# Two half copies of kept cache rows between the raw weight loads, in place of one whole copy behind them

## The chip, the cores and the metric

The kernel runs on one core of one Trainium2 chip. The metric is the device time of one execution in microseconds (us), the median of several runs. TensorE does the matmuls (PE in the profile, its weight loads PEld), VectorE is DVE, ScalarE is ACT, GpSimd is POOL, SyncE is SP. SP computes nothing here: it only waits and issues DMAs.

## What is computed

One inference step of one decoder layer, for a prompt of 512 tokens and 8 sampled tokens, 520 columns in all, in float32. In short:

```python
u = rms_norm(h, g_pre)
z = einsum('bsd,de->bse', u, w_in)                 # 2048 x 22528 weights
qa, ka, va, za, qr, kr, vr, zr, ga, gb = split(z)
# A: dilated window attention, three groups with windows 128, 512, 2048
full = concatenate([buf, stack([k_g, v_g])])       # cache rows, then the new row
new_win.append(full[:, S:])                        # sampled tokens: the cache moved up by one row
# B: retention, with a state for each sampled token
merged = sigmoid(ga) * (ya @ w_a_out) + sigmoid(gb) * (yr @ w_r_out)
h = h + rms_norm(merged @ w_o, g_post)
h = h + sigmoid(h @ w_ple_gate) * (p @ w_ple_proj)
```

The line with `new_win` is the one that matters. For each of the 8 sampled tokens and each of the three groups, the output cache is the input cache without its first row and with one new row at its end. The kept rows are therefore a plain copy from device memory to device memory, 168 pieces of about 1 MB in all, and nothing in the layer reads them afterwards.

## The kernel before

**Weights.** All projections run as 121 "pairs"; nearly every pair makes two blocks of 128 output columns. A pair's float32 weights come into `raw` in pieces of 512 KB, with one DMA each (`load`, line 538). ACT rounds a piece to the matmul type (`hi`, line 1094), DVE takes the rest that rounding left off (`lo`, line 1601), and TensorE multiplies with both parts (lines 593 and 598).

**Strassen pairs.** 97 of the 121 pairs (mode "S") use seven products in place of eight. They need sums and differences of the four pieces, which DVE forms in place: line 1611 needs the second load, lines 1597 and 1613 need the third, line 1616 the fourth. The loads come in the order (0,1), (0,0), (1,0), (1,1), and I call them first to fourth. Line 1597 stands on DVE three products ahead of the one in which TensorE needs it. In the same place DVE also evicts finished results of the pair before (line 1690), and TensorE turns some of these by a matmul with the identity (line 729), so an eviction that comes late can hold TensorE.

**Stages.** Pairs run in this order: 8 heads of attention with five pairs each (q0 q1, k0 k1, q2 k2, v0 v1, v2 z), 8 heads of retention with four pairs each, 16 gate pairs, 8 pairs of `w_a_out` (mode "A", two loads each), 8 of `w_r_out`, 8 of `w_o`, one of `w_ple_proj`, 8 of `w_ple_gate` (the first two of mode "Q", with two loads of 1 MB each).

**SP's order.** SP walks over the pairs once. For each it issues the pair's loads; before each load it waits until DVE is done with the piece that lay in the slot before (`read_until`, on `s_wready`). Behind the pair's last load it issues the pair's copies of kept rows (`keep_rows`, line 493): one in 72 pairs, two in 48, none in the pair of `w_ple_proj`, 168 in all of about 1 MB. All of these are DMAs of SP's one queue. In two places SP also waits for something else and loads other tensors (lines 545 to 554); there the pair's copies stand behind these waits. At the end SP waits for all copies (line 567).

**POOL's queue.** GpSimd issues its own DMAs on a queue of its own: stores of results, and for each attention head three loads of strided cache keys with a broadcast of the query (lines 2360 and 2361), in retention the states of the sampled tokens (lines 2400 and 2403) and cache values (line 2392). Both queues run on the same 16 DMA engines.

Of the kernel before, what the change touches and what calls it, by code (L numbers as in the profile page):

```python
# [13 lines left out]
P = 128  # L14
# [4 lines left out]
NS = 8  # L19
# [88 lines left out]
def build(nc, x_prompt, x_sample, cache0, cache1, cache2, state, p_prompt, p_sample, g_pre, w_in, g_ret,  # L108
# [48 lines left out]
    ATT, RET = 0, 5 * H  # L157
    GATE = RET + 4 * H
    WA = GATE + KD
    WR, WO, PL = WA + KD // 2, WA + KD, WA + KD + KD // 2  # L160
# [31 lines left out]
    part = stack.enter_context(nc.sbuf_tensor("partial_sums", [P, 3, HC], F32))  # L192
# [227 lines left out]
    def chunk(p, half, m):  # L420
        return raw[:, half, :, slot_of(p, half, m), :]
# [17 lines left out]
    def unit(p, half, m):  # L439
        return 2 * half + slot_of(p, half, m)  # L440

    def halves_loaded(p):

        if p.mode[0] == "A":
            return [(OPS[p.mode][0][0], m) for m in range(2)]
        if p.mode == "Q":
            return [(0, 0), (1, 0)]
        if p.mode == "S":
            return [(0, 1), (0, 0), (1, 0), (1, 1)]
        return [(half, m) for half in range(2) for m in range(2)]  # L450
# [31 lines left out]
            last_read[unit(p, *half_m)] = p.first + n  # L482


    def keep_rows(e, g, b, c):
        rows_kept = WIN[g] - 1
        chunk = {0: 1, 1: 4, 2: 16}[g]
        n = rows_kept * ROW // chunk
        src = caches[g][0].rearrange("b r k h d -> (b r k h d)")
        dst = wins[g][0].rearrange("b r k h d -> (b r k h d)")  # L490
        at = b * (WIN[g] * ROW) + c * n
        inner = n // P
        e.dma_start(dst[at:at + n].rearrange("(p m n) -> p m n", p=16, n=inner),
                    src[at + ROW:at + ROW + n].rearrange("(p m n) -> p m n", p=16, n=inner)).then_inc(s_copy, 16)
    N_COPIES = NS * (16 + 4 + 1)

    PLAIN_SLOT = (1, 2, 0)

# [15 lines left out]
    @block.sync  # L514
    def _(sp):
        sp.dma_start(ident[:], c_ident).then_inc(s_ident, 16)
        sp.dma_start(xs_nat[0:NS, :], x_sample[:, 0, :]).then_inc(s_xload[4], 16)
        for tb in range(TB):
            sp.dma_start(x_nat[tb], x_prompt[0, tb * P:(tb + 1) * P, :]).then_inc(s_xload[tb], 16)
        sp.wait_ge(s_begun, 1)  # L520

        def load(p, half, m):

            u = unit(p, half, m)
            if read_until[p.nth, u] >= 0:
                sp.wait_ge(s_wready, read_until[p.nth, u] + 1)
            if p.mode == "P":
                rows = w_proj[0][m * P:(m + 1) * P, half * 8 * P:(half + 1) * 8 * P]
                sp.dma_start(raw[:, half, :, m, :], rows.rearrange("p (n c) -> p n c", c=P)).then_inc(s_wload[u], 16)
                return  # L530
            if p.mode == "Q":
                r0 = ((p.nth - WG) * 2 + half) * 4 * P
                sp.dma_start(raw[:, half].rearrange("p (k a) m c -> p k (a m c)", a=2),
                             p.w[0][r0:r0 + 4 * P, 0:4 * P].rearrange("(k p) c -> p k c", p=P)).then_inc(s_wload[u], 16)
                return
            r0 = 0 if p.w is w_a else half * 8 * P
            rows = p.w[0][r0:r0 + 8 * P].rearrange("(k p) c -> p k c", p=P)
            sp.dma_start(chunk(p, half, m), rows[:, :, p.cols[m]:p.cols[m] + P]).then_inc(s_wload[u], 16)

        to_copy = iter([(g, b, c) for g in (2, 1, 0) for b in range(NS) for c in range((1, 4, 16)[g])])  # L540
        for p in pairs:
            for half_m in halves_loaded(p):
                load(p, *half_m)
            q = p.nth
            if q == WA - 3:
                sp.wait_ge(s_svfree, 1 + NS)
                sp.wait_ge(s_ytfree, H + 1)
                sp.wait_ge(s_stfree, H + 1)
                for n in range(H):
                    sp.dma_start(M[:, n, 0:T], y_scr[n]).then_inc(s_yin[n], 16)  # L550
            if q == WO + 3:
                sp.wait_ge(s_comb, 3 * 8)
                sp.dma_start(p_nat, p_prompt[0, 0].rearrange("(t p) c -> p t c", p=P)).then_inc(s_xload[5], 16)
                sp.dma_start(ps_nat[0:NS, :], p_sample[0, :, 0, :]).then_inc(s_xload[5], 16)
            if q < RET:
                copies = 2 if q % 5 == 3 else 1
            elif q < GATE or WA <= q < WR:
                copies = 1
            elif q == PL:
                copies = 0  # L560
            else:
                copies = 2
            for n in range(copies):
                keep_rows(sp, *next(to_copy))
        assert next(to_copy, None) is None

        sp.wait_ge(s_copy, 16 * N_COPIES)
        sp.wait_ge(s_osrow, 1)
        sp.dma_start(y_sample.rearrange("b o (q c) -> (b o) q c", q=4), osr[0:NS, :, 0:T]).then_inc(s_osst, 16)
        sp.wait_ge(s_osst, 16)  # L570
# [2021 lines left out]
def declare(nc, inputs):  # L2592

    arrays, args = {}, []
    for name, a in [(n, inputs[n]) for n in _INS] + list(constants().items()):
        a = np.ascontiguousarray(a)
        arrays[f"in_{name}"] = a
        args.append(nc.dram_tensor(f"in_{name}", a.shape, mybir.dt.from_np(a.dtype), kind="ExternalInput").ap())
    for i, shape in enumerate(_OUTS):
        args.append(nc.dram_tensor(f"out_{i}", shape, F32, kind="ExternalOutput").ap())  # L2600
    build(nc, *args)
    return arrays
# [10 lines left out]
```

## Time and profile before

| what | us |
|---|---|
| median of 3 runs (2748.03 to 2749.78) | 2748.04 |
| the profiled execution | 2748.8 |
| its span, from the first to the last instruction | 2747.0 |
| TensorE busy in it | 2696.4 |
| DVE busy | 2104.6 |
| ACT busy | 1276.1 |

The profiled execution took 1.8 us more than its span and lies 0.8 us above the median. A row of a timeline gives the start, the length, the engine, the line, the operation and what it writes and reads; in square brackets stands how long the engine had been idle before it, and what ended that. A DMA's row on SP tells only when it was issued; the view of DMA issues tells how long after that it landed.

### The profile page before, as it was taken

Reading aid. Unit: us, or ns where it says so; the run is one execution under the profiler, and the core shown is the slowest. Engines: PE = TensorE matmul, PEld = TensorE weight load, DVE = VectorE, ACT = ScalarE, POOL = GpSimd, SP = SyncE. Lnnn points to the kernel's source line nnn. Section 1 sums busy time; section 2 is a strip of 40 time slices with the busy share of each in tenths; the row PEclk is TensorE's granted clock in tenths of the full one; section 3 lists DMA queues with packets and bytes.
Section 4 is the critical chain, followed back from the end, with each engine's and each line's share of the span. In section 5 each row is a group of like instructions: output and inputs, shape, how many; then the busy total and the mean of one; then the engine's idle time right before and its main releaser. Section 6 shows DMA issues by size and latency. Waiting matters only on the chain.

```text
span 2747.0 us, 53576 instructions
## 1 busy us (share of the span) xinstructions
PE 2696.4 (98%) x21918; PEld 2659.8 (97%) x21918; DVE 2104.6 (77%) x2734; ACT 1276.1 (46%) x1890; POOL 350.6 (13%) x514
## 2 busy tenths in 40 slices
PE   8999999999999999999999999999999999999999
PEld 7999999999999999999999999999999999999998
DVE  7878778788787877788788888888775588887632
ACT  5445454454544535445444445544543244545322
POOL 2010000101001001222222122120001100002200
PEclk9999999999999999999999999999999999999999
DMA  8466656666666655666666676787678767566654
GB/s 268 135 187 182 197 180 195 186 182 201 178 195 191 182 179 182 192 211 218 204 213 209 197 219 207 220 277 260 223 274 295 252 196 225 190 231 211 202 163 139
DMA packets 550604, 566.52 MB, mean 206 GB/s; under 512 B 39424, under 2 KB 511296, under 8 KB 547152
## 3 DMA queue, kind: packets, MB, share of 16 engines
q1 hardware_dynamic: 488360, 428.39, 48.8%
q0 software_dynamic: 41008, 134.57, 16.1%
q10 hardware_dynamic: 20992, 0.13, 0.5%
q8 instruction: 174, 2.85, 0.4%
q14 instruction: 70, 0.57, 0.1%
HBM read 510.95 MB, written 228.23 MB: 269 GB/s over the span
## 4 chain that ended last, share of the span: by engine, by line
PE 74%; DVE 11%; DVEq 4%; issue 3%; DMA 3%; ACT 3%; ACTq 1%; SPq 0%; POOL 0%
PE acc L593 35%; PE acc L598 17%; PE acc L610 8%; PE acc L616 4%; DVE weights L1601 4%; DMA raw_weights<-in_w_in 3%; ACT weights L1094 1%; DVEq L1717 1%; PE aux L830 1%; PE aux L844 1%; DVE stage_buffers L1690 1%; PE aux L854 1%; PE aux L729 1%; DVE raw_weights L1613 1%; PE acc L1005 1%
## 5 line engine op out<-in xcount | busy, mean ns | idle before, releaser
L1094 ACT ACTIVATE weights<-raw_weights 128x1024 fp32r<-128x1024 f32 x759 | 803.5, 1060 | 1275.2 <-PE acc L593 458.4
L1601 DVE TENSOR_TENSOR weights<-raw_weights,weights 128x1024 fp32r<-128x1024 f32 x759 | 929.9, 1229 | 511.0 <-ACT weights L1094 387.1
L593 PE MATMUL acc<-moving,weights 128*128 128x260 f32 x6208 | 820.8, 285 | 0.6 <-DVE stage_buffers L1689 0.6
L593 PEld LDWEIGHTS acc<-moving,weights 128*128 128x128 f32 x6208 | 774.0, 189 | 2.2 <-DVE stage_buffers L1689 0.8
L593 PE MATMUL acc<-combined_moving,weights 128*128 128x260 f32 x4656 | 618.4, 285 | 4.4 <-DVE stage_buffers L1690 4.3
L593 PEld LDWEIGHTS acc<-combined_moving,weights 128*128 128x128 f32 x4656 | 581.4, 189 | 7.6 <-DVE stage_buffers L1690 5.0
L598 PE MATMUL acc<-moving,weights 128*128 128x260 f32 x3104 | 434.7, 282 | 0.0
L598 PEld LDWEIGHTS acc<-moving,weights 128*128 128x128 f32 x3104 | 398.2, 188 | 0.0
L598 PE MATMUL acc<-combined_moving,weights 128*128 128x260 f32 x2328 | 327.0, 283 | 0.0
L598 PEld LDWEIGHTS acc<-combined_moving,weights 128*128 128x128 f32 x2328 | 299.6, 189 | 0.0
L610 PE MATMUL acc<-moving,weights 128*128 128x260 f32 x2048 | 259.3, 284 | 1.4 <-DVE stage_buffers L1690 0.7
L610 PEld LDWEIGHTS acc<-moving,weights 128*128 128x128 f32 x2048 | 250.2, 188 | 2.8 <-DVE stage_buffers L1690 0.9
L1690 DVE SCALAR_TENSOR_TENSOR stage_buffers<-acc,partial_sums 128x260 f32<-128x260 f32 (+1 forms) x388 | 181.9, 469 | 34.1 <-PE acc L598 22.9
L1597 DVE TENSOR_TENSOR raw_weights<-raw_weights 128x1024 f32<-128x1024 f32 x97 | 118.2, 1218 | 24.8 <-DMA raw_weights<-in_w_in 22.8
L616 PE MATMUL acc<-moving,weights 128*128 128x260 f32 x1024 | 133.5, 282 | 0.0
L616 PEld LDWEIGHTS acc<-moving,weights 128*128 128x128 f32 x1024 | 127.6, 188 | 0.0
L1611 DVE TENSOR_TENSOR raw_weights<-raw_weights 128x1024 f32<-128x1024 f32 x97 | 118.2, 1219 | 5.6 <-DMA raw_weights<-in_w_in 5.6
L1613 DVE TENSOR_TENSOR raw_weights<-raw_weights 128x1024 f32<-128x1024 f32 x97 | 118.2, 1219 | 0.0
L1616 DVE TENSOR_TENSOR raw_weights<-raw_weights 128x1024 f32<-128x1024 f32 x97 | 118.2, 1219 | 0.0
L2335 POOL DMA_DIRECT2D out<-stage_buffers x56 | 37.5, 669 | 598.9 <-ACTq L1173 536.3
L1164 ACT ACTIVATE partial_sums<-acc 128x260 f32<-128x260 f32 x291 | 107.6, 370 | 1.2 <-DVE stage_buffers L1690 0.4
L2410 POOL DMA_DIRECT2D out<-stage_buffers x64 | 46.2, 725 | 342.9 <-DVEq L1997 285.1
(279 smaller groups left out, 2097.8 us busy)
## 6 DMA issues: line engine op xcount, KB each, us to landing
raw_weights<-in_w_in SPq DMA_DIRECT2D x352, 512.0 KB, 4.7
out<-in_cache_win SPq DMA_DIRECT2D x128, 1023.5 KB, 8.2
out<-in_cache_win SPq DMA_DIRECT2D x32, 1022.0 KB, 8.1
out<-stage_buffers POOLq DMA_DIRECT2D x104, 256.0 KB, 3.2
stage_buffers<-in_cache_win POOLq DMA_DIRECT2D x48, 512.0 KB, 7.1
stage_buffers<-in_state_ret POOLq DMA_DIRECT2D x64, 256.0 KB, 4.2
raw_weights<-in_w_r_out SPq DMA_DIRECT2D x32, 512.0 KB, 4.4
raw_weights<-in_w_o SPq DMA_DIRECT2D x32, 512.0 KB, 4.2
```

The costliest lines, as they stand in the source:

```text
L593: mm = pe.matmul(out, W[:, g % AHEAD, 0, kk, :], mov(up, kk), start=(start and kk == 0 and up == 0), stop=False, skip_group_check=True)
L598: mm = pe.matmul(out, W[:, g % AHEAD, 1, kk, :], mov(0, kk), start=False, stop=(stop and kk == EIGHT - 1), skip_group_check=True)
L610: mm = pe.matmul(acc[:, m, half, 0:HC], W[:, g % AHEAD, 0, kk, :], moving(first, half)(up, kk), start=(start and kk == 0 and up == 0), sto ...
L616: mm = pe.matmul(acc[:, m, half, 0:HC], W[:, g % AHEAD, 1, kk, :], moving(first, half)(0, kk), start=False, stop=(stop and kk == EIGHT - 1 ...
L1094: act.activation(slot(g, W[:, g % AHEAD, 0]), source(g), ACT.Copy).then_inc(s_whi, 1)
L1164: act.activation(part[:, i, :], acc[:, m, 1, 0:HC], ACT.Copy, scale=scale_of(p)).then_inc(s_read, 1)
L1597: dve.tensor_tensor(chunk(p, 0, 0), chunk(p, 0, 0), chunk(p, 1, 0), ALU.add).then_inc(s_sum, 1)
L1601: dve.tensor_tensor(slot(g, W[:, g % AHEAD, 1]), source(g), slot(g, W[:, g % AHEAD, 0]).bitcast(F32), ALU.subtract).then_inc(s_wready, 1)
L1611: dve.tensor_tensor(first, first, other, ALU.subtract).then_inc(s_sum, 1)
L1613: dve.tensor_tensor(first, chunk(p, 1, 0), first, ALU.subtract).then_inc(s_sum, 1)
L1616: dve.tensor_tensor(first, chunk(p, 1, 1), first, ALU.subtract).then_inc(s_sum, 1)
L1690: return dve.scalar_tensor_tensor(out=out, in0=bank, scalar=scale, in1=other_part, op0=ALU.mult, op1=ALU.add)
```

## The change

Each copy is cut into two of half its size. The halves go behind the loads of a pair instead of behind the last of them. With one copy in a pair of four loads, one half goes behind the second load and one behind the fourth. With two copies (four halves), one half goes behind each load. A pair of mode "A" with one copy has a half behind each of its two loads; a pair of mode "Q" with two copies has two halves behind each of its two loads. Loads, waits, bytes and the order of the rows copied stay as they are. In the two places where SP also waits for something else, the pair's copies now come ahead of that wait.

```diff
-    def keep_rows(e, g, b, c):
+    def keep_rows(e, g, b, c, part):
         rows_kept = WIN[g] - 1
         chunk = {0: 1, 1: 4, 2: 16}[g]
         n = rows_kept * ROW // chunk
...
         at = b * (WIN[g] * ROW) + c * n
-        inner = n // P
+        n = n // 2
+        at = at + part * n
+        inner = n // 64
         e.dma_start(dst[at:at + n].rearrange("(p m n) -> p m n", p=16, n=inner),
                     src[at + ROW:at + ROW + n].rearrange("(p m n) -> p m n", p=16, n=inner)).then_inc(s_copy, 16)
-    N_COPIES = NS * (16 + 4 + 1)
+    N_COPIES = 2 * NS * (16 + 4 + 1)
...
-        to_copy = iter([(g, b, c) for g in (2, 1, 0) for b in range(NS) for c in range((1, 4, 16)[g])])
+        to_copy = iter([(g, b, c, part) for g in (2, 1, 0) for b in range(NS) for c in range((1, 4, 16)[g])
+                        for part in range(2)])
         for p in pairs:
-            for half_m in halves_loaded(p):
+            q = p.nth
+            if q < RET:
+                copies = 2 if q % 5 == 3 else 1
+            elif q < GATE or WA <= q < WR:
+                copies = 1
+            elif q == PL:
+                copies = 0
+            else:
+                copies = 2
+            units = halves_loaded(p)
+            for n, half_m in enumerate(units):
                 load(p, *half_m)
-            q = p.nth
+                due = copies * (n + 1) * 2 // len(units) - copies * n * 2 // len(units)
+                for c in range(due):
+                    keep_rows(sp, *next(to_copy))
             if q == WA - 3:
                 sp.wait_ge(s_svfree, 1 + NS)
...
-            if q < RET:
-                copies = 2 if q % 5 == 3 else 1
-            elif q < GATE or WA <= q < WR:
-                copies = 1
-            elif q == PL:
-                copies = 0
-            else:
-                copies = 2
-            for n in range(copies):
-                keep_rows(sp, *next(to_copy))
         assert next(to_copy, None) is None
```

## Rows read from the trace of the kernel before

**Rows 1.** The page: busy us of each engine, and the chain that ended last.

```profile
PE 2696.4 (98%) x21918; PEld 2659.8 (97%) x21918; DVE 2104.6 (77%) x2734; ACT 1276.1 (46%) x1890; POOL 350.6 (13%) x514
PE 74%; DVE 11%; DVEq 4%; issue 3%; DMA 3%; ACT 3%; ACTq 1%; SPq 0%; POOL 0%
```

**Rows 2.** Who waited for whom: waiter, ended by, us in total, times, longest us.

```profile
DVE raw_weights L1597 <- DMA raw_weights<-in_w_in: 22.8, 12, 3.3
...
DVE raw_weights L1611 <- DMA raw_weights<-in_w_in: 5.6, 3, 4.2
```

**Rows 3.** The same view for TensorE alone.

```profile
PE aux L729 <- DVEq L1717: 8.2, 13, 1.7
...
PE acc L593 <- DVE stage_buffers L1690: 4.3, 2, 2.8
```

**Rows 4.** The same view for SP's queue.

```profile
SPq L538 <- DVE weights L1601: 2262.4, 436, 20.9
...
SPq L568 <- ACTq L1581: 38.0, 1, 38.0
```

**Rows 5.** Two copies issued one after the other, stage of w_r_out: timeline of SP, landing.

```profile
2256.51 0.59 SPq L493 DMA_DIRECT2D out<-in_cache_win  x1
...
out<-in_cache_win SPq DMA_DIRECT2D x1, 1022.0 KB, 7.2
...
2257.14 0.59 SPq L493 DMA_DIRECT2D out<-in_cache_win  x1
...
out<-in_cache_win SPq DMA_DIRECT2D x1, 1022.0 KB, 9.4
```

**Rows 6.** Two loads issued one after the other, same stage: timeline of SP, landing.

```profile
2201.98 0.37 SPq L538 DMA_DIRECT2D raw_weights<-in_w_r_out  x1
...
raw_weights<-in_w_r_out SPq DMA_DIRECT2D x1, 512.0 KB, 4.3
...
2202.40 0.73 SPq L538 DMA_DIRECT2D raw_weights<-in_w_r_out  x1
...
raw_weights<-in_w_r_out SPq DMA_DIRECT2D x1, 512.0 KB, 5.6
```

**Rows 7.** An attention pair of q2 k2: loads two and three, POOL's key load, DVE, TensorE.

```profile
750.86 0.37 SPq L538 DMA_DIRECT2D raw_weights<-in_w_in  x1
...
753.74 0.90 POOL L2360 DMA_DIRECT2D stage_buffers<-in_cache_win  x1 [3.92 <-DVE sample_keep L1854]
...
754.43 8.99 DMA raw_weights<-in_w_in
...
763.44 1.23 DVE L1597 TENSOR_TENSOR raw_weights<-raw_weights 128x1024 f32<-128x1024 f32 x1 [3.07 <-DMA raw_weights<-in_w_in]
...
767.38 0.66 PE L729 MATMUL aux<-ident,stage_buffers 128*128 128x128 f32 x4 [1.55 <-DVEq L1717]
```

**Rows 8.** The same pair one head later: DVE's wait for the third load, TensorE's wait.

```profile
877.08 1.23 DVE L1597 TENSOR_TENSOR raw_weights<-raw_weights 128x1024 f32<-128x1024 f32 x1 [1.76 <-DMA raw_weights<-in_w_in]
...
881.02 0.66 PE L729 MATMUL aux<-ident,stage_buffers 128*128 128x128 f32 x4 [0.23 <-DVEq L1717]
```

**Rows 9.** A pair of v2 z: second and third load issued, the third's landing, DVE's use.

```profile
457.86 0.37 SPq L538 DMA_DIRECT2D raw_weights<-in_w_in  x1
...
459.60 0.37 SPq L538 DMA_DIRECT2D raw_weights<-in_w_in  x1
...
raw_weights<-in_w_in SPq DMA_DIRECT2D x1, 512.0 KB, 5.7
...
466.38 1.22 DVE L1597 TENSOR_TENSOR raw_weights<-raw_weights 128x1024 f32<-128x1024 f32 x1
```

**Rows 10.** Gate stage: DVE's and TensorE's waits around the late loads.

```profile
1825.32 0.63 PE L914 MATMUL aux<-ident,stage_buffers 128*128 128x128 f32 x4 [1.28 <-DVE sample_keep L2002]
...
1834.55 1.23 DVE L1611 TENSOR_TENSOR raw_weights<-raw_weights 128x1024 f32<-128x1024 f32 x1 [4.21 <-DMA raw_weights<-in_w_in]
...
1840.23 3.10 PE L593 MATMUL acc<-combined_moving,weights 128*128 128x260 f32 x13 [2.75 <-DVE stage_buffers L1690]
```

## The prediction

> **What bounds the kernel.** I read the page first. TensorE is busy in 2696.4 us of the span of 2747.0 and makes up 74% of the chain that ended last [rows 1]. So 50.6 us of TensorE's idle time is all that any change of transfers can ever give back, start and end of the program included. DMAs make up 3% of the chain, some 82 us, but that counts a load's whole flight, most of which passes while TensorE works. The views of waits tell what is really lost. DVE waited for a load at line 1597 (the third load) 12 times for 22.8 us, at line 1611 (the second) 3 times for 5.6 us [rows 2]. There are 97 Strassen pairs, so in 85 of them the third load was there in time. Of this waiting TensorE sees less. Its waits for DVE that can come of late loads are 8.2 us at line 729 and 4.3 us at line 593 [rows 3].
>
> Eight of the 12 waits at line 1597 fall in one kind of pair, q2 k2 (and its like at the head of retention), once a head. [Rows 7] show how: POOL issues a key load at 753.74, SP the third load at 754.43, and the two queues share the DMA engines, so that the load takes 8.99 us. DVE waits 3.07 us, and TensorE, at line 729, 1.55 us. One head later DVE waits 1.76 us and TensorE 0.23 us [rows 8]. So about 1.5 us of a late third load is covered (3.07 - 1.55 = 1.52; 1.76 - 0.23 = 1.53), and the rest reaches TensorE one for one. The other four waits lie in the gate stage, where TensorE lost 1.28 and 2.75 us [rows 10].
>
> **The change, part by part.** Time moves only if a load that is late already comes later or earlier, or if one that comes in time loses all its cover.
>
> *What a half costs the queue.* SP's DMAs follow each other in one queue. Two whole copies issued at 2256.51 and 2257.14 land after 7.2 and 9.4 us, that is 2257.14 + 9.4 - 2256.51 - 7.2 = 2.8 us apart [rows 5]: a copy holds the queue for 2.8 us, and a half, by its bytes, for 1.4 us. Two loads land 2202.40 + 5.6 - 2201.98 - 4.3 = 1.7 us apart [rows 6]; a load of the half's size is the upper bound of a half's stay, 1.7 us, and 0 the lower. I take 1.4 us, because a copy is nearer in kind.
>
> *168 more issues on SP.* One takes 0.59 us [rows 5], 99 us in all. SP stands 2262.4 us waiting for DVE before its loads [rows 4], so this hides; if that cover is gone, a load is issued up to 0.6 us later. No wait is added. Where the copies are moved ahead of SP's two other waits, nothing changes, since neither has an entry among SP's waits. At the end SP waits 38.0 us for the last output rows [rows 4], not for copies.
>
> *The half behind the second load.* It now stands in the queue ahead of the third load, which has the least cover. Behind a second load issued g us earlier, the third load loses 1.7 + 1.4 - g us, at most 1.4. A pair of v2 z has one of the tightest third loads that still come in time. There g = 459.60 - 457.86 = 1.74 us, so that 1.4 us is lost; the load lands after 5.7 us, at 465.30, and line 1597 takes it at 466.38, 1.1 us later [rows 9]. What 1.4 us leave over is 0.3 us of waiting on DVE, and the 1.5 us of cover found above hides that. Only the 12 pairs that wait already can pass it on. I put the other 85 at 0, with 2 us as the upper bound.
>
> *The eight q2 k2 pairs.* Here g = 754.43 - 750.86 = 3.57 us [rows 7], more than 1.7 + 1.4 = 3.1 us: load and half are through before the third load comes. But POOL's key load comes 2.88 us behind the second load, and may meet the last 0.2 us of the half. Nothing else of this pair's traffic is new. Bounds: 0 and the whole half, 8 x 1.4 = 11.2 us. I take 0.25 us each, 2 us, nearest to the row's own overlap of 0.2.
>
> *The gate stage.* These pairs have a half behind every load. Three of the four late pairs reach TensorE or nearly do. If each loses 1.4 us, that is 4.2 us. Against this, the halves that were queued up behind the fourth load now leave earlier, POOL's stores and state loads meet shorter copies, and the crowd that made the second load late by 4.21 us [rows 10] may dissolve: at best both of TensorE's waits go, 1.28 + 2.75 = 4.0 us. I take +1 us, a little on the side of the loss.
>
> *The half behind the first, and behind the fourth load.* Behind the first load the queue empties before SP may issue the second. Behind the fourth one half stands in place of one or two whole copies, so the next pair's first load comes sooner; no row of DVE or ACT waits for it in a Strassen pair, so 0. In the "Q" pairs the first load of the next pair has one MB ahead in place of two, which can bring ACT its weights sooner; TensorE's waits [rows 3] have no entry of that stage that goes back to a load, so 0 again.
>
> *Sum.* 2 + 1 = +3 us on a profiled execution of 2748.8 us, a span of 2747.0 us and 1.8 us around it, and that lies 0.8 us above the median. On the median: 2748.0 + 3 = 2751.0 us.
>
> **A rule that speaks against it.** A half's stay came out as 1.4 to 1.7 us [rows 5, 6], so a DMA of half the size holds the queue for little more than half the time. The Trainium skill, page "DMA: Bandwidth & Descriptors", section "Rules for kernel authors", asks for DMAs of 1 MiB and more for bandwidth, and its section on the anatomy of one DMA gives each a fixed cost of about 2.0 us. By that page 168 more DMAs would cost an estimated 336 us if the fixed part held the queue; the landings 2.8 and 1.7 us apart speak against this [rows 5, 6].
>
> **The rivals.** *(B) The third load pays the half in full.* The place is the q2 k2 pairs: if the half is still on the engines when POOL's key load arrives, half, keys and third load share them, and the load lands later by the half's whole 1.4 us, of which no cover is left. Price 11.2 us, and 4.2 us in the gate stage: 2748.0 + 15.4 = 2763 us. It decides from 0.7 us per pair on (8 x 0.7 = 5.6 us). For it: these loads are late every head, so each further delay counts at once. Against it: g of 3.57 us.
>
> *(C) A half holds the queue like a DMA with a fixed part of its own.* Its stay is then that of a load, 1.7 us or more, in the same 11 places: 11 x 1.7 = 19 us, 2767 us. The page named above would make it more. For it: a load of the half's bytes does hold it for 1.7 us; against it: g again.
>
> *(D) The gate stage comes free.* The waits of 1.28 and 2.75 us go, and the q2 k2 pairs gain a little from an emptier queue: 2748 - 4 = 2744 us, and 2741 us if 3 of their some 7 us go too. Against it: nothing in [rows 7] waits for a copy.
>
> *(E) It is not quite what it says.* In the 48 pairs with two copies a half stands behind every load, so the fourth load has two halves ahead. It lands well before line 1616, which waits for no DMA ([rows 2] hold all of DVE's waits for loads). This costs nothing.
>
> **How the numbers follow.** A measurement of this kernel tells about 0.2% from no change, 5.5 us: the same is 2742.5 to 2753.5 us. My forecast, 2744 to 2753 us, has 0.58, all of it the same. B has 0.27 and C 0.05, both slower. D has 0.10, of which 0.04 stays the same and 0.06 is faster. That gives faster 0.06, same 0.62, slower 0.32. The range goes from D's 2744 to B's 2763; outside lie C, D's far end and the upper end of B, under 0.2 together.
>
> **What would show it.** Right: 336 copy issues of half the size; DVE's waits at line 1597 in number up to some 20 but with a sum under 35 us; TensorE's wait at line 729 near 8 to 11 us; third loads in ordinary pairs landing 1.0 to 1.4 us later than before. Wrong: line 729 or 593 waiting 10 us more (B), landings of third loads later by 2 us and more (C), or the two waits of [rows 10] gone (D). My forecast would be wrong as a whole if SP's issues were held up by the longer row of DMAs, so that loads were issued later, which SP's own row of issues would show.

## The result, and the profile after

| | before | after |
|---|---|---|
| median (20 runs each) | 2749.25 us | 2753.83 us |
| lowest to highest | 2743.66 to 2752.64 us | 2750.32 to 2760.18 us |
| profiled execution, its span | 2748.80 us, 2747.0 us | 2750.61 us, 2748.8 us |

The ratio is 1.0018, interval [1.0011, 1.0025]: 4.6 us between the medians, a small loss, right at the 0.2% that a measurement of this kernel tells from no change. The forecast was 3 us, and no change. The runs after are also spread wider, upwards above all. The profiled execution of after is one of the quick ones, 3.2 us under its median, so it shows less than the whole loss; a second look at the same kernel, further down, caught a worse one. (One of that look's five executions took 4405.6 us, in a slow state; its median in the table holds all five, its ratio the other four.)

The lines of the changed kernel are numbered 5 higher from the copies on: 1597 is 1602, 1611 is 1616, 729 is 734, 593 is 598, 538 is 540. The page, busy time of each engine and the chain, answers to [rows 1]:

```profile
PE 2696.0 (98%) x21918; PEld 2658.2 (97%) x21918; DVE 2104.3 (77%) x2734; ACT 1275.3 (46%) x1890; POOL 349.7 (13%) x514
...
PE 72%; DVE 12%; DVEq 5%; DMA 4%; issue 4%; ACT 3%; ACTq 1%; SPq 0%; POOL 0%
```

The span less TensorE's busy time is its idle time: 52.8 us, as against 50.6 us before. That pair of numbers, busy and idle, is the best summary of every run below. The views of waits (waiter, ended by, us in total, times, longest us), DVE, then TensorE, then SP, answer to [rows 2 to 4]:

```profile
DVE raw_weights L1602 <- DMA raw_weights<-in_w_in: 32.0, 16, 4.3
DVE raw_weights L1616 <- DMA raw_weights<-in_w_in: 2.0, 1, 2.0
DVE raw_weights L1602 <- DMA raw_weights<-in_w_r_out: 0.6, 1, 0.6
...
PE aux L734 <- DVEq L1722: 10.3, 14, 2.7
...
PE acc L598 <- DVE stage_buffers L1695: 5.4, 5, 2.2
...
SPq L540 <- DVE weights L1606: 2090.8, 424, 20.2
...
SPq L573 <- ACTq L1586: 36.6, 1, 36.6
```

DVE's waits for third loads grew from 22.8 to 32.6 us, and TensorE's at line 734 from 8.2 to 10.3 us. SP still stands 2090.8 us ahead of its loads, so its 168 more issues are hidden. That one profile does not show where the loss is made: of the 9.8 us more on DVE, 2.8 us fall in the eight q2 k2 pairs and 4.7 us in the gate stage.

The pair of [rows 7] in the changed kernel, from the timelines of SP, POOL, DVE and TensorE, and from the landings of second load, half and third load, in this order:

```profile
753.04 0.37 SPq L540 DMA_DIRECT2D raw_weights<-in_w_in  x1
753.45 0.59 SPq L495 DMA_DIRECT2D out<-in_cache_win  x1
756.61 0.37 SPq L540 DMA_DIRECT2D raw_weights<-in_w_in  x1
...
755.92 0.90 POOL L2365 DMA_DIRECT2D stage_buffers<-in_cache_win  x1 [3.92 <-DVE sample_keep L1859]
...
765.10 1.23 DVE L1602 TENSOR_TENSOR raw_weights<-raw_weights 128x1024 f32<-128x1024 f32 x1 [2.55 <-DMA raw_weights<-in_w_in]
...
769.04 0.66 PE L734 MATMUL aux<-ident,stage_buffers 128*128 128x128 f32 x4 [1.02 <-DVEq L1722]
```

```profile
raw_weights<-in_w_in SPq DMA_DIRECT2D x1, 512.0 KB, 4.5
...
out<-in_cache_win SPq DMA_DIRECT2D x1, 511.8 KB, 5.4
...
raw_weights<-in_w_in SPq DMA_DIRECT2D x1, 512.0 KB, 8.5
```

Here is the step of the prediction that was off. The second load lands at 753.04 + 4.5 = 757.5, the half at 753.45 + 5.4 = 758.9. They are 1.3 us apart (1.3 to 2.1 us over the eight pairs), so the stay of 1.4 us was about right, at the low end. But the half lands 2.9 us after POOL's key load was issued (2.3 to 3.1 us over the eight), not 0.2 us. Not all of that is sharing: by the DMA packets in the trace the key load's first packet starts 1.6 us after its issue, and over the eight pairs the half's last packet ends 0.1 to 1.1 us after that. In this pair it did no harm (TensorE waits 1.02 us, before 1.55 us); in another TensorE waits 2.73 us (before 0.81 us).

The pair of v2 z from [rows 9] went as worked out: landing of the third load after 7.2 us in place of 5.7, DVE late by 0.29 us (0.3 us forecast), and no wait of TensorE behind it:

```profile
raw_weights<-in_w_in SPq DMA_DIRECT2D x1, 512.0 KB, 7.2
```

```profile
467.71 1.23 DVE L1602 TENSOR_TENSOR raw_weights<-raw_weights 128x1024 f32<-128x1024 f32 x1 [0.29 <-DMA raw_weights<-in_w_in]
```

In the gate stage, [rows 10], the second load was late by 2.04 us in place of 4.21, and TensorE's two waits are 1.19 and 1.51 us in place of 1.28 and 2.75; three new ones of 0.30, 0.38 and 1.01 us make up for it, 4.4 us in all against 4.0:

```profile
1829.26 0.63 PE L919 MATMUL aux<-ident,stage_buffers 128*128 128x128 f32 x4 [1.19 <-DVE sample_keep L2007]
...
1836.31 1.23 DVE L1616 TENSOR_TENSOR raw_weights<-raw_weights 128x1024 f32<-128x1024 f32 x1 [2.04 <-DMA raw_weights<-in_w_in]
...
1842.92 2.19 PE L598 MATMUL acc<-combined_moving,weights 128*128 128x260 f32 x16 [1.51 <-DVE stage_buffers L1695]
```

One thing about that old wait was not read before the prediction. The view by windows gives, for each stretch, its length and the busy us of PE, PEld, DVE, ACT, POOL, then the granted clock of TensorE, the DMA share and GB/s. The stretch of the 2.75 us wait, kernel before, then the same place after:

```profile
1839.00:1843.00 4.00, 2.77 (x13) 2.77 (x14) 3.66 (x5) 2.38 (x4) 0.34 (x1) 0.59 0.73 305
```

```profile
1842.00:1846.00 4.00, 3.08 (x25) 3.08 (x26) 3.66 (x6) 2.39 (x4) 0.64 (x1) 1.00 0.17 65
```

Before, the granted clock behind the wait was 0.59: most of the stretch at the lower level, 1.2 GHz. After it, behind the shorter wait, it stayed at 1.00, 2.4 GHz. So a stall of TensorE can cost more than its own length. That became the second half of the story.

### The profile page after: what moved, and what is told of

Read it like the earlier page. It is cut to its first block, busy times and chain, and to the rows that moved or that the text cites. A ratio compares the mean times of both kernels' runs of the same rounds, so it can differ in the third digit from the quotient of the medians.

```text
span 2748.8 us, 53744 instructions
## 1 busy us (share of the span) xinstructions
PE 2696.0 (98%) x21918; PEld 2658.2 (97%) x21918; DVE 2104.3 (77%) x2734; ACT 1275.3 (46%) x1890; POOL 349.7 (13%) x514
## 4 chain that ended last, share of the span: by engine, by line
PE 72%; DVE 12%; DVEq 5%; DMA 4%; issue 4%; ACT 3%; ACTq 1%; SPq 0%; POOL 0%
PE acc L598 34%; PE acc L603 16%; PE acc L615 8%; DVE weights L1606 4%; PE acc L621 4%; DMA raw_weights<-in_w_in 4%; DVEq L1722 2%; ACT weights L1099 2%; PE aux L835 1%; PE aux L849 1%; DVE stage_buffers L1695 1%; PE aux L859 1%; DVE raw_weights L1618 1%; PE aux L734 1%; DVE raw_weights L1621 1%
```

## The experiments

The theory: the loss is made in the eight q2 k2 pairs, where the half is still under way when POOL's two loads come. The rivals: more and smaller DMAs cost as such; the loss is spread over all stages; it comes from the gate stage. All runs in one table, each measured beside the kernel before on the same chip; "idle" is span less busy, and DVE's waits for second and third loads are those for w_in:

| run | median us | ratio, interval | span | TensorE busy | idle | DVE: third, second load |
|---|---|---|---|---|---|---|
| before (profile) | 2749.25 | | 2747.0 | 2696.4 | 50.6 | 22.8, 5.6 |
| after | 2753.83 | 1.0018 [1.0011, 1.0025] | 2748.8 | 2696.0 | 52.8 | 32.0, 2.0 |
| a1_after_again | 2759.8 | 1.0035 [1.0021, 1.0049] | 2763.2 | 2704.1 | 59.1 | 41.4, 2.4 |
| e1_halves_last | 2747.68 | 0.9998 [0.9990, 1.0007] | 2746.7 | 2695.2 | 51.5 | 23.7, 5.6 |
| e2_whole_second | 2888.89 | 1.0507 [1.0493, 1.0522] | 2885.8 | 2741.2 | 144.6 | 162.6, 0 |
| e3_spare_q2k2 | 2750.84 | 1.0005 [0.9995, 1.0014] | 2752.4 | 2696.4 | 56.0 | 35.8, 3.7 |
| e7_half_q2k2 | 2756.96 | 1.0028 [1.0017, 1.0039] | 2756.0 | 2701.4 | 54.6 | 27.7, 5.9 |
| e8_whole_q2k2 | 2770.39 | 1.0074 [1.0062, 1.0086] | 2770.0 | 2709.1 | 60.9 | 35.9, 6.5 |
| e4_first_and_last | 2746.68 | 0.9991 [0.9982, 0.9999] | 2746.4 | 2696.9 | 49.5 | 21.1, 6.1 |
| e4b_first_last_again | 2747.17 | 0.9995 [0.9986, 1.0005] | 2746.8 | 2696.7 | 50.1 | 23.3, 5.4 |
| e5_spare_gate | 2752.19 | 1.0015 [1.0004, 1.0026] | 2748.6 | 2694.3 | 54.3 | 26.8, 6.4 |
| e9_whole_first | 2788.33 | 1.0145 [1.0129, 1.0161] | 2795.7 | 2711.0 | 84.7 | 20.3, 56.5 |
| e10_whole_split | 2751.90 | 1.0001 [0.9989, 1.0014] | 2750.1 | 2697.8 | 52.3 | 14.6, 4.2 |
| e6_no_copies | 2746.03 | 0.9985 [0.9976, 0.9994] | 2741.6 | 2693.5 | 48.1 | 24.4, 0.2 |

**The changed kernel once more.** No edit.

> The changed kernel itself, once more, beside the next three. Theory (a half in the queue ahead of the third load costs where that load has no cover) and rival (168 more DMAs cost something each, wherever they stand) expect the same: 3 to 6 us over the kernel before, a ratio of 1.001 to 1.002.

1.0035, with a profiled execution 16 us longer than before's. The excess is 8.5 us of idle time and 7.7 us of busy time. The idle time is at the suspected place (view of TensorE's waits; 8.2 us before):

```profile
PE aux L734 <- DVEq L1722: 18.2, 14, 3.6
```

One of its q2 k2 pairs: timelines of SP, POOL, DVE, TensorE; then landings of the half, POOL's key load and the third load; then TensorE in stretches of 4 us:

```profile
528.51 0.62 SPq L495 DMA_DIRECT2D out<-in_cache_win  x1
531.67 0.37 SPq L540 DMA_DIRECT2D raw_weights<-in_w_in  x1
...
530.99 0.90 POOL L2365 DMA_DIRECT2D stage_buffers<-in_cache_win  x1 [3.92 <-DVE sample_keep L1859]
...
542.72 1.22 DVE L1602 TENSOR_TENSOR raw_weights<-raw_weights 128x1024 f32<-128x1024 f32 x1 [5.10 <-DMA raw_weights<-in_w_in]
...
546.65 0.69 PE L734 MATMUL aux<-ident,stage_buffers 128*128 128x128 f32 x2 [3.57 <-DVEq L1722]
```

```profile
out<-in_cache_win SPq DMA_DIRECT2D x1, 511.8 KB, 5.5
...
stage_buffers<-in_cache_win POOLq DMA_DIRECT2D x1, 512.0 KB, 7.0
...
raw_weights<-in_w_in SPq DMA_DIRECT2D x1, 512.0 KB, 11.0
```

```profile
543.00:547.00 4.00, 0.43 (x3) 0.35 (x3) 3.86 (x5) 1.73 (x2) 0.00 (x0) 0.77 0.03 12
547.00:551.00 4.00, 4.00 (x20) 4.00 (x19) 3.71 (x4) 0.77 (x2) 0.00 (x0) 0.50 0.25 70
551.00:555.00 4.00, 4.00 (x27) 3.85 (x26) 2.72 (x4) 1.44 (x2) 1.45 (x2) 0.88 0.95 274
555.00:559.00 4.00, 4.00 (x36) 4.00 (x35) 2.70 (x5) 2.04 (x4) 0.54 (x1) 1.00 0.96 297
```

The issues stand to each other as in the pair shown above (the half 2.48 us ahead of the key load, there 2.47; the third load 0.68 us behind it, there 0.69), and the half again lands some 3 us after the key load's issue. Yet the third load took 11.0 us, there 8.5. So the same traffic is served differently from one pair to the next. DVE is late by 5.10 us, TensorE by 3.57 (their difference is 1.53 us), and then its clock is granted at 0.50, 1.2 GHz, for a whole stretch: 20 matmuls recorded in 4 us, as against 36 at full clock further on. Rival B's delay is real, in some of these pairs; line 734 waits 10 us more than line 729 did before, which is the sign that the prediction named for B.

**All halves behind the last load.** The number and size of the DMAs are those of the change, the place within a pair is that of before.

```diff
-                due = copies * (n + 1) * 2 // len(units) - copies * n * 2 // len(units)
+                due = 2 * copies if n == len(units) - 1 else 0
```

> Halving alone: all halves of a pair stand behind its last load, where the whole copies stood before. Theory (the place costs): no change from before, a ratio of 0.999 to 1.001, third loads landing as before (4.6 us in an ordinary pair). Rival (the number of DMAs costs): the whole loss of 3 to 6 us is here, a ratio of 1.001 to 1.002.

0.9998 [0.9990, 1.0007]. That 168 DMAs are more, and half as large, costs nothing here; rival C falls, and the place alone is left. The rule of the Trainium skill weighed in the prediction (page "DMA: Bandwidth & Descriptors", sections "Anatomy of one DMA — SWDGE (gpsimd) path" and "Rules for kernel authors": a fixed 2.0 us for each DMA, and 1 MiB or more in each) doesn't show in this time. The page fits the 2.0 us to DMAs that GpSimd issues, which the prediction did not say; these are SP's.

**The changed kernel, with the q2 k2 pairs spared.**

```diff
+                if q < RET and q % 5 == 2 or q == RET + 2:
+                    due = 2 * copies if n == len(units) - 1 else 0
```

> The changed kernel, but in the eight pairs of q2 k2 kind, whose third load is late already, both halves stand behind the fourth load. Theory: the part of the loss that lies in these pairs goes, 1 to 4 us of the 3 to 6; a ratio to before of 1.000 to 1.0015, and TensorE's wait at the identity matmuls back near 8.2 us. Rival: 1.0018 as in the changed kernel.

1.0005 [0.9995, 1.0014], against 1.0018 for the change: by these times the eight pairs hold most of the loss, about 0.0013 x 2749 = 3.6 us of 5. The two intervals just overlap; that of the second look at the change, measured beside this run, does not. (Here and in the next two runs the condition takes in a ninth pair, q2 k2 of the first head, which is no Strassen pair.) The profile of this run does not bear the theory out: it is of the slowest of the 11 executions, TensorE's wait at the identity matmuls (line 736 here) was 9.9 us where 8.2 were expected, and DVE waited 35.8 us for third loads, more than in the first look at the change. One third load of the eight took 10.7 us with no half in its pair, so a half is not the only thing that makes these loads late.

**The reverse: a half behind the second load in the q2 k2 pairs alone.** To the run with all halves behind the last load:

```diff
+                if q < RET and q % 5 == 2 or q == RET + 2:
+                    due = copies if n in (1, 3) else 0
```

> The halves stand behind the last load everywhere, except in the eight q2 k2 pairs, which keep one half behind the second load as in the changed kernel. Theory (the loss is made in these pairs: the half is still under way when POOL's key load comes, and the third load lands later): nearly the changed kernel's whole loss, ratio 1.001 to 1.004, some 3 to 11 us, DVE's wait at the line of the third load 28 to 42 us as against 23.7 us with all halves behind the last load. Rival (the loss is spread thin over all stages by 1.2 to 1.5 us less slack in every third load): these eight pairs alone give under 1 us, ratio 0.9998 to 1.0003.

1.0028 [1.0017, 1.0039], 2748.0 to 2766.0 us over 12 runs. Nine halves out of 336, moved by two places, make a loss of the whole size, and its scatter; beside 0.9998 with all halves behind the last load, that settles the place. DVE's wait, 27.7 us, was just under the theory's 28 to 42 us: in the profiled execution the clock fell behind 3 of the eight pairs, and the others lost little. The scatter goes with the clock: the longest execution, 2766.0 us, had a mean granted clock of 0.991, the shortest, 2748.0 us, 0.996.

**Both halves there.** The same edit with `due = 2 * copies if n == 1 else 0`.

> As the run with halves behind the second load in the eight q2 k2 pairs alone, but there both halves stand behind the second load: the suspected cost is doubled, in the same places. Theory (third load one more half, 1.4 to 1.7 us, later in each of the eight pairs; and where TensorE then stands still for over 2 us its granted clock falls to half for some 4 us, which costs 1.7 to 2.5 us more, as it did behind gaps of 2.10 and 3.57 us in the changed kernel's second look): 8 x 1.5 = 12 us more from the load and 5 to 8 pairs x 1.7 to 2.5 us from the clock, together 20 to 35 us over the kernel before, ratio 1.007 to 1.013. Rival (the delay is passed on one for one and the clock is an accident of single executions): 12 us over the run with one half there, ratio 1.005 to 1.007. Second rival (only the place behind the second load counts, not the size): the same as with one half.

1.0074 [1.0062, 1.0086], 21.6 us: inside the theory's 20 to 35 us and above both rivals, but the interval reaches into the first rival's 1.005 to 1.007. What decides against that rival is the clock of every execution: its mean over the whole program was 0.989 to 0.993 in all five, and 0.995 to 0.998 in all 29 of the kernel before beside them. So its fall is no accident of the profiled one. The page's busy line, DVE's and TensorE's waits, and one pair in windows of 4 us:

```profile
PE 2709.1 (98%) x21918; PEld 2673.4 (97%) x21918; DVE 2104.2 (76%) x2734; ACT 1276.1 (46%) x1890; POOL 349.7 (13%) x514
...
DVE raw_weights L1604 <- DMA raw_weights<-in_w_in: 35.9, 9, 5.3
...
PE aux L736 <- DVEq L1724: 21.4, 14, 3.8
...
427.00:431.00 4.00, 0.76 (x4) 0.76 (x5) 3.77 (x5) 2.12 (x3) 0.00 (x0) 0.70 0.01 4
431.00:435.00 4.00, 4.00 (x20) 4.00 (x19) 3.81 (x4) 0.38 (x1) 0.00 (x0) 0.50 0.37 103
```

Idle time grew by 60.9 - 50.6 = 10.3 us, busy time by 2709.1 - 2696.4 = 12.7 us, with the same 21918 matmuls. So more than half of this loss is not waiting but TensorE at the lower clock behind its waits. Cut into stretches of 4 us, start and end of the program left aside, the trace has the clock below 0.97 in 9 places (7 of them in the eight pairs); before it had 3. That is 12.7 / 6 = 2.1 us for each place. A group of 16 matmuls of 128x260 takes 3.81 us behind the stall of 3.80 us in this kernel, and 2.15 us behind one of 2.73 us after which the clock stayed up (timelines of TensorE, this kernel and the changed one):

```profile
430.24 1.11 PE L736 MATMUL aux<-ident,stage_buffers 128*128 128x128 f32 x4 [3.80 <-DVEq L1724]
431.01 3.81 PE L600 MATMUL acc<-combined_moving,weights 128*128 128x260 f32 x16
```

```profile
425.38 0.66 PE L734 MATMUL aux<-ident,stage_buffers 128*128 128x128 f32 x4 [2.73 <-DVEq L1722]
425.80 2.15 PE L598 MATMUL acc<-combined_moving,weights 128*128 128x260 f32 x16
```

**Whole copies behind the second load, everywhere.**

```diff
+                if n == len(units) // 2 - 1:
+                    for c in range(copies):
+                        keep_rows(sp, *next(to_copy))
```

> Place alone, and more of it: the whole copies of a pair stand behind its second load (behind the first in pairs of two loads). A whole copy holds the queue for 2.8 us, two for 5.6 us. Theory: the third load lands 2.3 to 2.8 us later in pairs with one copy and some 5 us later in pairs with two, past the cover of 1 to 3 us before DVE's line 1597 and of 1.5 us behind it in the 36 Strassen pairs with two copies: 20 to 60 us slower than before, a ratio of 1.007 to 1.022. Rival (the number of DMAs costs): no more DMAs than before, so a ratio of 0.999 to 1.001.

1.0507, 139.7 us. Neither theory had said so much. Of 138.8 us of span 94.0 us are idle (144.6 - 50.6) and 44.8 us busy (2741.2 - 2696.4). The view of DVE's waits says where:

```profile
DVE raw_weights L1599 <- DMA raw_weights<-in_w_in: 162.6, 58, 10.5
...
DVE raw_weights L1599 <- DMA raw_weights<-in_w_r_out: 21.4, 5, 5.5
DVE raw_weights L1599 <- DMA raw_weights<-in_w_o: 16.1, 5, 5.0
```

68 of the 97 third loads are late. That is the ground on which the change stands: in its first look a half of 1.4 us made only five third loads wait that had been in time, by 0.2 to 0.9 us each and with no wait of TensorE behind them, while one or two whole copies are more than most pairs have to spare. The clock takes the rest: below 0.97 in 27 places, 24 more than before, 44.8 / 24 = 1.9 us each, close to the 2.1 us of the run before this one.

**Halves behind the first load in place of the second, twice.**

```diff
-                due = copies * (n + 1) * 2 // len(units) - copies * n * 2 // len(units)
+                due = copies if n in (0, len(units) - 1) else 0
```

> The halves that stand behind the second load stand behind the first in place of it (in pairs of two copies two halves behind the first and two behind the last). Theory (behind the first load the queue has 5 to 7 us before the second is issued, so nothing of it meets the third load or POOL's key load): as the kernel before, ratio 0.999 to 1.0005, DVE's wait at the line of the third load 22 to 30 us. Rival (any half between a pair's loads costs, since it takes DMA engines from a load with little slack; then the second load is the late one): DVE's wait at the line of the second load above 10 us and a ratio of 1.001 to 1.004, as the changed kernel.

0.9991 [0.9982, 0.9999].

> The kernel with halves behind the first and the last load once more, to see whether it is faster than the kernel before: it was 0.9991 [0.9982, 0.9999]. If the emptier queue ahead of the next pair's first load is worth something: 0.998 to 0.9995 again. If the first result was chance: 0.9995 to 1.0005.

0.9995 [0.9986, 1.0005]. A half between loads costs nothing that these runs could tell where there is room behind it. Whether it is a gain of 1 to 2 us on the kernel before stays open: one interval just leaves out no change, the other has it. Both intervals lie below the changed kernel's.

**The gate stage spared.** The changed kernel with

```diff
+                if GATE <= q < WA:
+                    due = 2 * copies if n == len(units) - 1 else 0
```

> The changed kernel, but in the 16 pairs of the gate stage all halves stand behind the last load. Theory (the gate stage gives back about what it takes, the loss is that of the q2 k2 pairs): within 2 us of the changed kernel, ratio 1.001 to 1.003 to the kernel before. Rival (the gate stage makes a third or more of the loss): 2 to 4 us less than the changed kernel, ratio 1.0005 or under. Second rival (the halves behind every load are a gain there): 1 to 4 us more than the changed kernel, and TensorE's waits of 1 to 3 us at 1825 to 1840 us come back.

1.0015 [1.0004, 1.0026], as the changed kernel within the intervals. So the rival's 1.0005 is hardly left, but a loss of 1 or 2 us in the gate stage, or a gain, can't be told from nothing. In the profile the second rival's wait came back: DVE waits 6.4 us for a second load, TensorE 5.8 us behind it, and the clock falls there.

**Whole copies, all behind the first load.** As the run with whole copies behind the second, with `if n == 0:`.

> Whole copies, all behind the first load (half of a pair's loads behind it are then without any copy). Theory (what counts is whether the copy is through before the next transfer that has little slack): in the 85 or so pairs with one copy the first load has 5 to 7 us before the second is issued and load and copy need 1.7 + 2.8 = 4.5 us, so no loss; in pairs with two copies they need 7.3 us and reach into the second load, so that the gate stage loses some us: ratio 0.999 to 1.002. Rival (whole copies between loads are what cost 140 us behind the second load, whatever the place): a ratio over 1.01.

1.0145, more than the theory had for it, but not for the rival's reason: DVE waits at line 1613 for second loads of w_in 22 times, 56.5 us. In the trace these are, but for two, pairs with two copies (one in each head of attention, and the gate stage; w_r_out adds four waits, 7.6 us). In a pair of the gate stage the first load is issued at 1909.06 and lands after 4.0 us, the two copies land at 1917.19 and 1921.30, and the second load, issued at 1913.84, lands only at 1923.64, after 9.8 us. The mechanism was right, the size was taken far too small, by the same error as in the prediction: 1.7 + 5.6 = 7.3 us from the spacing of landings, where issue to landing of load and copies is 12.2 us.

**One whole copy behind the first load, the second behind the last.**

```diff
+                due = min(copies, 1) if n == 0 else copies - 1 if n == len(units) - 1 else 0
+                for c in range(due):
+                    keep_rows(sp, *next(to_copy))
```

> Whole copies; one behind the first load of every pair, the second, where a pair has two, behind the last. Theory (a whole copy is through before the second load comes, 1.7 + 2.8 = 4.5 us as against 5 to 7 us, and only the two copies one after the other reached it): the loss of the run with all copies behind the first load, 1.0145, goes, ratio 0.998 to 1.0005, DVE's wait for second loads under 10 us as against 56.5 us there. Rival (already one whole copy ahead of the second load costs): DVE's wait for second loads over 20 us and a ratio over 1.003.

1.0001 [0.9989, 1.0014], waits for second loads 4.2 us. The loss of the run before goes, as the theory said; by this time a whole copy does no harm where a half does none.

**No copies at all.**

> No copies of kept cache rows at all: those rows of the three windows are left out of the output. It bounds what any placement of the copies can give. Theory (copies behind the last load are hidden but for the gate stage): 0 to 6 us less than the kernel before, ratio 0.998 to 1.000; DVE's wait at the line of the third load still 12 to 20 us, since POOL's key load makes the q2 k2 pairs' third load late without any copy. Rival (the copies slow every load through the DMA engines): ratio under 0.997.

0.9985 [0.9976, 0.9994]: about 4 us (1.6 to 6.6 by the interval) is all that the 168 copies cost in the kernel before, so an order of them can hardly gain more. In the trace that is the gate stage: TensorE's 4.0 us of waits there are gone, and the fall of the clock behind them. DVE's wait for third loads is 24.4 us even so, above the 12 to 20 us expected; that lateness is not the copies' doing.

## Why the prediction was right or wrong

**No change as the sign: right, at its edge.** Forecast 2751.0 us, ratio 1.0011 on the median of before; measured 1.0018 [1.0011, 1.0025]. (The forecast's ratio is on the median that it had, 2748.04 us.) The interval reaches a little over the 0.2% named, and the second look, 1.0035 [1.0021, 1.0049], lies over it, so that it came out as no change was partly luck.

**More and smaller DMAs, and SP's issues: right.** 336 halves, the same time when they stand in the old place (0.9998), SP's cover 2090.8 us.

**The 85 pairs in time, at 0: right.** The v2 z pair lost 1.5 us of landing (1.4 forecast), 0.29 us on DVE (0.3), nothing on TensorE. Five of these pairs waited in all, 2.5 us on DVE. With the q2 k2 pairs spared, 1.0005 [0.9995, 1.0014] is left, which has 0 in it.

**The eight q2 k2 pairs at 2 us: wrong step, right bounds.** "Load and half are through before the third load comes" failed. The stay of 1.4 us was about right (1.3 to 2.1 measured), but it was added to a load's stay of 1.7 us counted from the issue, and the load lands 4.5 us after it. So the half lands 2.9 us after the issue of POOL's key load, not 0.2; by packets the two overlap for up to 1.1 us in the first look at the change and 0.8 to 1.3 us in the second. The eight pairs alone measured 1.0028 x 2748.78 - 2748.78 = 7.7 us, interval 4.7 to 10.7, inside the 0 to 11.2 us given. Rival B named this mechanism and this place; its delay came in some pairs and executions only, which fits a time between the forecast and B's 2763 us. TensorE's waits in the eight pairs say how unevenly: 7.6 us before, 10.4 us in the first look at the change, 17.9 us in the second, 14.0 us in the run with the half in these pairs alone, 22.4 us with both halves there. Where no half stands in this place, in the runs with all halves behind the last load, with these pairs spared and without copies, it was 8.3, 11.0 and 10.3 us, so the 10.4 us of the first look shows nothing by itself; the times do.

**A delay passed on one for one: incomplete.** The 1.5 us of cover before TensorE held at line 734 (5.10 - 3.57 = 1.53, 4.26 - 2.73 = 1.53). But behind some of the longer stalls the clock falls, at some 2 us more. The row for it was in the trace of before, in the gate stage, and was not read. No wait of these eight pairs before had shown it; the longest of them, 1.7 us at line 729 [rows 3], kept the full clock.

**The gate stage at +1 us: not told apart from 0.** In the profiled execution its two old waits shrank, as rival D had it, and three small ones came, 4.4 us against 4.0; what went was the fallen clock. Sparing the stage moved nothing measurable.

**What stays open:** why the same three transfers, issued at the same distances, take 8.5 us in one pair and 11.0 us in another. Two things can be read in the traces. Four runs have one half in this place (both looks at the change, the gate stage spared, the eight pairs alone), 32 pairs. The 12 third loads that took over 9.3 us there all had a half that landed 2.98 us or more after the key load's issue; of the other 20, five had. And the slow load seems to wait for a single one of the 16 DMA engines: in the last microsecond before the load of 11.0 us landed, the engines' share was 0.08 and they moved 22 GB/s (one of 16 is 0.06), before the load of 8.5 us 491 GB/s (view by windows, the same columns as above):

```profile
541.70:542.70 1.00, 1.00 (x11) 1.00 (x10) 0.00 (x0) 0.00 (x0) 0.00 (x0) 1.00 0.08 22
764.08:765.08 1.00, 1.00 (x10) 1.00 (x9) 0.00 (x0) 0.00 (x0) 0.00 (x0) 1.00 1.62 491
```

By the landing of the slow one 15 of the 16 packets of the half behind the fourth load had begun; with a packet to each engine, 15 engines were through with both loads. The Trainium skill, page "DMA: Bandwidth & Descriptors", section "Queues, rings and completion order", says that each DMA engine takes turns between the queues that have work on it, a packet at a time. That fits a third load that slows down while POOL's loads last: in the pair of 8.5 us SP's queue ran 190 packets and POOL's 9 from 760.5 to 761.0 us, and 99 and 40 from 762.5 to 763.0 us. But no run here shows what leaves one engine behind in one pair and not in the next.

## What to carry to other kernels

A transfer that nobody waits for still stands ahead of one that somebody does: put it behind the load with the longest stretch before the next issue (behind the first or the last here, which cost nothing that these runs could tell), and count what must fit into that stretch from issue to landing (3.8 to 4.5 us for the second load in these pairs of the changed kernel), not from the spacing between landings (1.7 us). Where another engine's queue starts transfers at a fixed distance, as POOL does here 2.9 us behind the second load, that is the end of the stretch. And compare TensorE's busy time as well as its idle time: the same number of matmuls with a longer busy time means that the clock fell behind the waits.

## What was not expected of the hardware

The clock behind short stalls. In the second look at the changed kernel, stalls of 2.10 and 3.57 us at line 734 were followed by a granted clock of 0.57 and 0.50 in stretches of 4 us; in the first look one of 2.73 us kept 1.00 throughout. Other runs are wider apart: with all halves behind the last load a stall of 3.08 us in the gate stage kept it, with the q2 k2 pairs spared one of 1.78 us lost it, and with both halves in these pairs one of 2.32 us kept it and one of 2.27 us lost it. So the length of a stall alone does not say whether the clock falls, and the expectation of that last run, which went by the length, was too simple. Behind one that brings it down, TensorE lost 1.9 to 2.1 us more, as much again as many of the stalls themselves.
